# Grouped matmul forms in a feed-forward, and another order of loads and fills at a program's head

**Profiler page.** The page is one execution under the profiler, slowest core; times in us unless marked ns, Lnnn a source line. Parts: engine busy times, 40 slices in busy tenths (PEclk is TensorE's granted clock), DMA queues, the critical chain, the costliest instruction groups (busy, mean ns, idle before and its releaser), DMA issues.

```text
span 1990.7 us, 29507 instructions
## 1 busy us (share of the span) xinstructions
PE 1949.0 (98%) x10724; PEld 1673.6 (84%) x10724; DVE 1380.0 (69%) x1900; ACT 1137.5 (57%) x1682; POOL 55.8 (3%) x123
## 2 busy tenths in 40 slices
PE   7999999999999999999999998999999999999998
PEld 6888988888888878888888887788888888978887
DVE  5666676667766785666776677476667666767666
ACT  5555565555655565655465556555556555556553
POOL 2000000000100000000000000000000000000000
PEclk9999999999999999999999999999999999999999
DMA  6555534556555453455655543345555555535553
GB/s 209 189 188 196 170 127 148 191 190 196 177 192 190 153 177 120 148 190 190 205 175 190 190 152 125 101 145 189 190 177 187 190 189 169 180 117 169 190 190 116
DMA packets 242720, 342.31 MB, mean 172 GB/s; under 512 B 11981, under 2 KB 194906, under 8 KB 242650
## 3 DMA queue, kind: packets, MB, share of 16 engines
q1 hardware_dynamic: 242272, 341.34, 52.6%
q10 hardware_dynamic: 378, 0.02, 0.0%
HBM read 340.27 MB, written 1.05 MB: 171 GB/s over the span
## 4 chain that ended last, share of the span: by engine, by line
PE 90%; DVE 4%; ACT 4%; DMA 1%; issue 1%; SPq 0%; POOL 0%; POOLq 0%; DVEq 0%; ACTq 0%
PE psum L447 33%; PE psum L590 31%; PE psum L594 16%; PE psum L880 4%; DVE wlo L434 3%; ACT whi L420 2%; PE psum L478 1%; PE psum L845 1%; PE psum L922 1%; PE psum L1520 1%; PE psum L941 1%; PE psum L855 0%; DMA raw<-in_ffn_wi 0%; PE psum L1494 0%; PE psum L1190 0%
## 5 line engine op out<-in xcount | busy, mean ns | idle before, releaser
L590 PE MATMUL psum<-xT,whi 128*128 128x512 f32 x2816 | 724.9, 394 | 10.7 <-DVE wlo L434 10.7
L420 ACT ACTIVATE whi<-raw,gains 128x512 fp32r<-128x512 f32 (+2 forms) x900 | 571.3, 708 | 272.5 <-PE psum L590 197.3
L434 DVE SCALAR_TENSOR_TENSOR wlo<-raw,gains,whi 128x512 fp32r<-128x512 f32 (+2 forms) x900 | 611.7, 741 | 77.8 <-ACT whi L420 77.6
L590 PEld LDWEIGHTS psum<-xT,whi 128*128 128x128 f32 x2816 | 505.5, 189 | 102.9 <-DVE wlo L434 14.6
L594 PEld LDWEIGHTS psum<-xT,wlo 128*128 128x128 f32 x2816 | 385.7, 191 | 29.3 <-DVE xT L473 1.4
L594 PE MATMUL psum<-xT,wlo 128*128 128x256 f32 x2816 | 396.9, 283 | 0.1
L430 DVE TENSOR_TENSOR wlo<-raw,whi 128x2048 fp32r<-128x2048 f32 x100 | 229.1, 2291 | 91.1 <-ACT whi L416 91.1
L447 PE MATMUL psum<-whi,xT 128*128 128x512 f32 (+2 forms) x848 | 272.0, 390 | 9.4 <-DVE mix L1699 2.4
L703 DVE TENSOR_TENSOR gate_in_T<-psum,low 128x512 f32<-128x512 f32 x88 | 60.8, 691 | 288.4 <-ACT low L649 288.4
L447 PE MATMUL psum<-whi,hidT_hi 128*128 128x512 f32 x640 | 249.3, 390 | 0.0
L447 PE MATMUL psum<-wlo,hidT_hi 128*128 128x512 f32 x640 | 249.0, 389 | 0.0
(11 more groups left out here) (190 smaller groups left out, 1394.0 us busy)
## 6 DMA issues: line engine op xcount, KB each, us to landing
raw<-in_ffn_wi SPq DMA_DIRECT2D x352, 512.0 KB, 4.5
raw<-in_ffn_wo SPq DMA_DIRECT2D x176, 512.0 KB, 4.2
raw<-in_sb_w_in SPq DMA_DIRECT2D x48, 512.0 KB, 4.5
raw<-in_ml_w_in SPq DMA_DIRECT2D x24, 512.0 KB, 4.5
raw<-in_sb_w_out SPq DMA_DIRECT2D x16, 512.0 KB, 4.2
raw<-in_ml_w_out SPq DMA_DIRECT2D x8, 512.0 KB, 4.0
raw<-in_mla_w_out SPq DMA_DIRECT2D x8, 512.0 KB, 4.0
raw<-in_mla_w_in SPq DMA_DIRECT2D x4, 512.0 KB, 4.1
```

What stands on the lines that cost most here:

```text
L420: last = act.activation(whi[:, slot, r], raw[:, slot, r], ACT.Copy, scale=gain_col(p.gain + k))
L434: last = dve.scalar_tensor_tensor(wlo[:, slot, r], raw[:, slot, r], gain_col(p.gain + k), hi[:, r], op0=ALU.mult, op1=ALU.subtract)
L590: return pe.matmul(psum[:, 4 + blk, :], whi[:, slot, cols(k)], xT[:, 4 * part + k, :, :].rearrange("p a n -> p (a n)"), start=first, stop= ...
```

**Starting point.**

- time, median of 3 runs: 1992.4 us (1992.33 to 1996.11)
- the profiled execution: 1992.38 us, its span 1990.7 us, granted clock 0.998
- TensorE busy: 1949.0 us, 98% of the span
- VectorE, ScalarE busy: 1380.0 us (69%), 1137.5 us (57%)
- DMA: 342.31 MB, mean 172 GB/s
- chain that ended last: PE 90%, DVE 4%, ACT 4%, DMA 1%

**Task.**

```python
def rmsnorm(x, g):
    xf = x.astype(jnp.float32)
    y = xf * lax.rsqrt(jnp.mean(xf * xf, axis=-1, keepdims=True) + EPS)
    return (y * g.astype(jnp.float32)).astype(x.dtype)

def swiglu(x, wi, wo):
    gate, up = jnp.split(x @ wi, 2, axis=-1)
    return (jax.nn.silu(gate) * up) @ wo

def reference(...):
    h = x                                           # (1, 256, 1024) float32
    for i in range(DEPTH):                          # 4 layers; D_FF = 2816
        h = h + 0.5 * swiglu(rmsnorm(h, ln_ffn1[i]), ffn1_wi[i], ffn1_wo[i])
        u = rmsnorm(h, ln_mix[i])
        ...                                         # mix: one of three mixers, in turn
        h = h + mix
        h = h + 0.5 * swiglu(rmsnorm(h, ln_ffn2[i]), ffn2_wi[i], ffn2_wo[i])
    return rmsnorm(h, ln_final)
```

**Patch.** In the feed-forward, `up_block` is replaced by `up_both` and `up_rest`. Piece A does its 16 both matmuls and then its 16 rest, piece B its 16 rest and then its 16 both. The first piece of a feed-forward does so as well, with the wait for fill 3's split still ahead of block 3's first matmul. In the first chunk ScalarE and VectorE convert the second chunk's piece B earlier: ScalarE before the gate's work, VectorE between the sum of the up half and the product.

At the head, `x` is loaded on ScalarE's queue in four transfers by column halves, ahead of that queue's small ones; SyncE's queue loads the first piece by k tiles, each pair with a semaphore of its own. All four fills of `x` come ahead of the first piece, which is converted and multiplied by k tiles.

```diff
@@ -254,7 +254,10 @@
         h_done = sem("h_done")
         ssq_done = sem("ssq_done")
         rstd_done = sem("rstd_done")
-        x_loaded = sem("x_loaded")
+        x_loaded = [sem(f"x_loaded{nh}") for nh in range(HALVES)]
+        first_loaded = [sem(f"first_loaded{nh}") for nh in range(HALVES)]
+        first_hi = sem("first_hi")
+        first_lo = sem("first_lo")
         gains_loaded = sem("gains_loaded")
         par_loaded = sem("par_loaded")
         const_done = sem("const_done")
@@ -408,7 +411,7 @@
         def convert_act(act, p, m, c=0):
 
             slot = m % RING
-            act.wait_ge(raw_loaded[slot], 32 * (m // RING + 1) + 32 * c)
+            act.wait_ge(raw_loaded[slot], 32 * (m // RING + (slot > 0)) + 32 * c)
             if not isinstance(c, int) or m + 3 * c >= RING:
                 act.wait_ge(piece_used, m + 3 * c - (RING - 1))
             if p.gain is None:
@@ -435,6 +438,29 @@
                                                 op0=ALU.mult, op1=ALU.subtract)
             last.then_inc(lo_ready, 1)
 
+        def first_act(act, tiles):
+
+            p = piece_at(0)
+            for k in tiles:
+                if k % 2 == 0:
+                    act.wait_ge(first_loaded[k // 2], 32)
+                r = slice(k * p.cols, (k + 1) * p.cols)
+                act.activation(whi[:, 0, r], raw[:, 0, r], ACT.Copy,
+                               scale=gain_col(p.gain + k)).then_inc(first_hi if k < p.tiles - 1 else hi_ready, 1)
+
+        def first_dve(dve, tiles):
+
+            p = piece_at(0)
+            for k in tiles:
+                dve.wait_ge(*((first_hi, k + 1) if k < p.tiles - 1 else (hi_ready, 1)))
+                r = slice(k * p.cols, (k + 1) * p.cols)
+                dve.scalar_tensor_tensor(wlo[:, 0, r], raw[:, 0, r], gain_col(p.gain + k), whi[:, 0, r].bitcast(F32),
+                                         op0=ALU.mult, op1=ALU.subtract).then_inc(first_lo if k < p.tiles - 1 else lo_ready, 1)
+
+        def first_wait(pe, k):
+
+            pe.wait_ge(*((first_lo, k + 1) if k < piece_at(0).tiles - 1 else (lo_ready, 1)))
+
         def converts(eng, convert, *positions):
             for n in positions:
                 if n < n_pieces:
@@ -496,7 +522,7 @@
             if j:
                 pe.wait_ge(h_done, 4 * (j - 1) + g + 1)
             else:
-                pe.wait_ge(x_loaded, 16 * TT)
+                pe.wait_ge(x_loaded[g // 2], 16 * TT)
             fill_pe(pe, h, FILL_BANK[g], *GROUPS[g])
 
         def norm_split(eng, j, g):
@@ -506,12 +532,16 @@
         def norm_act(act, j):
             for g in range(4):
                 norm_split(act, j, g)
-                if j == 0 and g in (1, 2):
-                    converts(act, convert_act, g - 1)
-                if g >= 2:
-                    t = g - 2
+                if j == 0 and g % 2:
+                    first_act(act, (g - 1, g))
+                if j == 0 and g == 3:
+                    converts(act, convert_act, 1)
+                for t in (g - 2,) if j and g >= 2 else (0, 1) if g == 3 else ():
                     if j:
                         act.wait_ge(h_done, 4 * (j - 1) + 3 + t)
+                    else:
+                        act.wait_ge(x_loaded[0], 16 * TT)
+                        act.wait_ge(x_loaded[1], 16 * TT)
                     act.activation(y[:, t, :], h[:, t, :], ACT.Square, accum_out=ssq[:, t:t + 1]).then_inc(ssq_done, 1)
 
         def norm_dve(dve, j, scale):
@@ -536,11 +566,15 @@
             norm_split(dve, j, 1)
             if j:
                 residual(3)
+                norm_split(dve, j, 2)
+                converts(dve, convert_dve, subs[j].piece0 + 1)
+                norm_split(dve, j, 3)
             else:
-                converts(dve, convert_dve, 0)
-            norm_split(dve, j, 2)
-            converts(dve, convert_dve, subs[j].piece0 + 1)
-            norm_split(dve, j, 3)
+                first_dve(dve, (0, 1))
+                norm_split(dve, j, 2)
+                norm_split(dve, j, 3)
+                first_dve(dve, (2, 3))
+                converts(dve, convert_dve, 1)
 
         def first_piece(pe, j):
 
@@ -548,7 +582,10 @@
             p = piece_at(s.piece0)
             slot = s.piece0 % RING
             norm_fill(pe, j, 2)
-            pe.wait_ge(lo_ready, s.piece0 + 1)
+            if j:
+                pe.wait_ge(lo_ready, s.piece0 + 1)
+            else:
+                norm_fill(pe, j, 3)
             if s.kind == "sb":
                 pe.wait_ge(tr_read, q + 2)
                 m = turned_half(pe, s, 0, 0, 0)
@@ -556,12 +593,15 @@
                 m = turned_half(pe, s, 0, 0, 1)
             elif s.kind == "ffn":
                 pe.wait_ge(tr_read, q + 2)
-                up_block(pe, slot, 0, 0)
-                norm_fill(pe, j, 3)
-                up_block(pe, slot, 0, 1)
-                up_block(pe, slot, 0, 2)
+                up_both(pe, slot, 0, 0, None if j else lambda k: first_wait(pe, k))
+                if j:
+                    norm_fill(pe, j, 3)
+                up_both(pe, slot, 0, 1)
+                up_both(pe, slot, 0, 2)
                 pe.wait_ge(tr_read, q + 4)
-                m = up_block(pe, slot, 0, 3)
+                up_both(pe, slot, 0, 3)
+                for blk in range(4):
+                    m = up_rest(pe, slot, 0, blk)
             else:
                 for t in range(TT):
                     if t:
@@ -584,23 +624,21 @@
                 first_piece(pe, j)
 
 
-        def up_block(pe, slot, part, blk):
-
-            def both(k, first):
-                return pe.matmul(psum[:, 4 + blk, :], whi[:, slot, cols(k)], xT[:, 4 * part + k, :, :].rearrange("p a n -> p (a n)"),
-                                 start=first, stop=False, skip_group_check=True)
-
-            def rest(k, first):
-                return pe.matmul(psum[:, 4 + blk, 0:SEQ], wlo[:, slot, cols(k)], xT_hi[:, 4 * part + k, :],
-                                 start=first, stop=part == 1 and k == 3, skip_group_check=True)
-
-            def cols(k):
-                return slice(k * 2 * FC + blk * P, k * 2 * FC + (blk + 1) * P)
-
-            order = (both, rest) if blk % 2 == 0 else (rest, both)
-            for n, kind in enumerate(order):
-                for k in range(4):
-                    i = kind(k, part == 0 and n == 0 and k == 0)
+        def up_both(pe, slot, part, blk, ready=None):
+
+            for k in range(4):
+                if ready:
+                    ready(k)
+                i = pe.matmul(psum[:, 4 + blk, :], whi[:, slot, k * 2 * FC + blk * P:k * 2 * FC + (blk + 1) * P],
+                              xT[:, 4 * part + k, :, :].rearrange("p a n -> p (a n)"),
+                              start=part == 0 and k == 0, stop=part == 1 and k == 3, skip_group_check=True)
+            return i
+
+        def up_rest(pe, slot, part, blk):
+
+            for k in range(4):
+                i = pe.matmul(psum[:, 4 + blk, 0:SEQ], wlo[:, slot, k * 2 * FC + blk * P:k * 2 * FC + (blk + 1) * P],
+                              xT_hi[:, 4 * part + k, :], start=False, stop=False, skip_group_check=True)
             return i
 
         def ffn_pe(pe, s):
@@ -608,14 +646,22 @@
 
             def up(m, c, part, between=None):
                 pe.wait_ge(lo_ready, m + 3 * c + 1)
-                for blk in range(4):
-                    if part == 0 and blk % 2 == 0:
-                        pe.wait_ge(proj_read, 2 * b0 - 1 + blk // 2 + 2 * c)
-                    i = up_block(pe, m % RING, part, blk)
-                    if part and blk == 1:
-                        i.then_inc(proj_done, 1)
-                        if between:
-                            between()
+                if part == 0:
+                    for blk in range(4):
+                        if blk % 2 == 0:
+                            pe.wait_ge(proj_read, 2 * b0 - 1 + blk // 2 + 2 * c)
+                        up_both(pe, m % RING, 0, blk)
+                    for blk in range(4):
+                        i = up_rest(pe, m % RING, 0, blk)
+                else:
+                    for blk in range(4):
+                        up_rest(pe, m % RING, 1, blk)
+                    for blk in range(4):
+                        i = up_both(pe, m % RING, 1, blk)
+                        if blk == 1:
+                            i.then_inc(proj_done, 1)
+                            if between:
+                                between()
                 i.then_inc(piece_used, 1)
 
             def chunk(c):
@@ -681,12 +727,11 @@
                     up_low(c)
                     convert_act(act, ffn_piece(s, "B", c + 1), n0 + 3, c)
 
-            converts(act, convert_act, n0 + 2)
+            converts(act, convert_act, n0 + 2, n0 + 3)
             rows_act(act, s, 0)
             gate_low(0)
+            up_low(0)
             gate(0)
-            up_low(0)
-            converts(act, convert_act, n0 + 3)
             chunk(1)
```

(22 more changed lines are left out.)

**Predicted.** TensorE, busy in 98% of the span, was taken to bound the kernel. From 1992.4 us, grouping -5, earlier conversion -4, entries +10 and head -5 gave 1988 us, expected within 1979 to 1994.

**After the run.** About level: a run takes 0.18% less time than it did.

The changed kernel takes 1988.97 us (median of 11 runs, 1988.08 to 1991.74) against 1992.4 us before (median of 11, 1991.12 to 1996.11): a ratio of 0.9982, 95% interval 0.9974 to 0.9990.

The account below looks back on a forecast made before the run.

Parts of the forecast that it names:

- The loss at the entries: Entry of the seven later feed-forwards: TensorE stands 1.5 us before block 3 for fill 3's split; 10 us lost.
- The gain of grouping: Feed-forward chunks: three of four pairs of form changes vanish, about 0.06 us a chunk; 5 us saved over 88 chunks.
- The earlier conversion: First chunks: removes TensorE's wait of 0.5 to 0.6 us for the second chunk's piece B; 8 times, 4 us saved.
- The head: Kernel's start: second piece, bound by its own load and conversion, begins near 20 us, not 25.45; 5 us saved.

**Why the prediction was right.**

The kernel became 3.4 us faster, to 1988.97 us; 1988 had been forecast, as a loss between three gains. The main cause of so small an outcome is a new wait: at the entry of each of the seven later feed-forwards TensorE stands 1.4 us for VectorE's split of fill 3. With that split alone moved ahead of the conversion that stands before it, at these seven entries, and nothing else altered, the kernel took 1976.4 us, 12.6 us less.

- The loss at the entries was forecast from the order on VectorE: the split stands behind a conversion of 2.7 us, and grouping takes away the rest matmuls that had covered it; 1.5 us, seven times, 10 us. The profile has seven waits, 9.8 us in all, and two feed-forwards in a row come 1.7 us closer together without the wait (184.9 us in place of 186.6). Of the 0.3 us by which this is more than the recorded wait, 0.16 is the way an idle time is counted: from the recorded end of the matmul before, 0.39 us after its start, where the next could have started after 0.23. The term was slightly small: 12 us by that run.
- The gain of grouping was forecast as 0.06 us for each of 88 chunks, 5 us, from the steps in the old trace: 0.227 us for a both matmul, 0.230 behind rest, 0.12 for rest. The chunk went from 16.61 to 16.55 us. With the changes of form doubled by a one-word edit of the kernel before, the chunk took 16.69 us and the kernel 1997.75 us, so it is the number of changes that costs, about 0.02 us a pair. Behind a run of rest, the first five both matmuls step by 0.23 to 0.24 us and the later ones by 0.227. The weight loads change there too: at the first rest a load starts 0.22 us ahead of its matmul (64.44 against 64.66), at the next both matmul 0.12 us ahead (68.37 against 68.49). That the shorter lead is what slows the five is not shown. The Trainium skill, in "TensorE: Matmul & The Clock Gate", "Step-by-step: what each phase is for", says that TensorE pulls weight loads ahead of matmuls in flight while the matmuls keep their order; the trace agrees, with loads 0.12 to 0.22 us ahead.
- The earlier conversion was forecast to remove a wait of 0.5 to 0.6 us in each first chunk, 4 us. These waits are gone. But the term had the wrong meaning: with this conversion put back to its later place, and ScalarE's `up_low` behind the gate's work again, the kernel took 1999.4 us, 10 us more, because the grouped form then meets a second wait in each first chunk, 0.4 us beside the old one of 0.5, for the banks of blocks 2 and 3. As the entries stood, the change without this reordering was slower than the kernel before, by 7 us, in spite of the faster head; the reordering is a condition of the grouping and no gain by itself beyond the old waits. How much of the 10 us belongs to the conversion's place and how much to ScalarE's earlier `up_low` no run separates.
- The head was forecast to give 5 us, the second piece beginning near 20 us, bound by its own load and conversion. That step was wrong in its reason and a little in its size. With the head alone changed the kernel took 1986.5 us, 5.5 us less than before by the medians, and the second piece began 4.5 us earlier in its trace; in the changed kernel's own it began at 21.55 us. Its conversion was done at 18.98 us, so that its own load and conversion did not bind it. What held it was TensorE's own first piece: 14 matmuls at 0.47 us each, with a granted clock of 0.50, the lower level, up to 19.3 us. The old head ran its first matmuls at that pace too (four in 2.07 us, against 1.07 in a chunk), but the new one puts all 14 there. By an estimate from the steps, the low clock took about 14 x 0.2 = 2.8 us at the new head, against 4 x 0.2 for both and 12 x 0.09 for rest and fill matmuls, 1.9 us, at the old one: part of the earlier start was given back.

So the right time came from terms of about the right size, two of them (the earlier conversion and the head) with a reason that the runs corrected. The closeness is in part luck. By the runs, grouping gives 5 us, the old waits 5 (0.47 + 0.16 us, eight times), the head 4 to 4.5, and the entries cost 12: 2 to 3 us of gain where 4 had been forecast, and 3.4 were measured.

**What to carry to other kernels.**

When work is regrouped on a busy engine, look for the waits that the old order happened to cover: here 5 us of saved form changes cost 12 us at seven entries, and the remedy was the order of two instructions on another engine, not of the matmuls. A helper that serves several kinds of stages needs its order checked at each kind: the same swap gained 1.7 us at a feed-forward's entry and brought a wait of 1.3 us at three of the four mixers'. Undoing one part of a change that has several tells more than its size: a part with a small gain of its own can be what makes another part bearable.

**What the runs showed of the hardware.**

The small loads of the gains landed later with the new head, though they still stand ahead of the first weight piece on their queue: TensorE's first instruction, which waits for them, started at 5.06 to 6.13 us in the five traces with the new head (6.13 in the changed kernel), against 3.60 and 3.77 us in the two with the old one. The new head puts the large loads of `x` on the other queue and splits the first piece's load; no run tells which of the two does it.

The first piece's matmuls begin at the lower clock with either head. The view of stretches can hide this: the kernel before and the one with twice the changes of form have the same head and the same pace there, 2.07 us for the first four both matmuls, but the view gives a granted clock of 1.00 for the one and of 0.50 for the other (length of the stretch, busy time of TensorE, weight load, VectorE, ScalarE and GpSimd, granted clock, DMA share, GB/s):

```profile
17.00:19.00 2.00, 1.93 (x5) 1.54 (x6) 2.00 (x5) 1.30 (x3) 0.60 (x1) 1.00 0.31 81
```

```profile
17.00:19.00 2.00, 1.80 (x4) 1.49 (x5) 2.00 (x5) 1.43 (x3) 0.48 (x1) 0.50 0.24 64
```

The 1.00 stands where the trace holds no record of the clock yet. In the kernel before, the first record is one of the full clock and begins at 21.30 us; ahead of it both matmuls step by 0.43 us and rest matmuls by 0.21, and from 21.43 both matmuls step by 0.23. With the head alone changed, the same 14 matmuls of the first piece took 6.18 us; they step by 0.43 us up to 18.30 and by 0.22 from 18.57, and the first record begins at 18.36. So it is in all seven traces: the step falls where a record of the full clock begins, for the first piece at 16.9 to 19.3 us in the five with the new head and at 20.7 and 21.3 us in the two with the old. The low clock sets the pace there, and the second piece begins earlier or later (20.3 to 21.6 us) with the time at which it ends.

The latent-attention mixer varies from execution to execution with the granted clock. The same stretch of the profiles before, after, and with the head alone changed (columns as above):

```profile
1260.00:1280.00 20.00, 16.75 (x91) 13.96 (x92) 6.43 (x9) 9.57 (x23) 0.00 (x0) 0.91 0.17 54
```

```profile
1260.00:1280.00 20.00, 17.72 (x91) 14.61 (x90) 5.64 (x7) 7.19 (x19) 0.00 (x0) 0.87 0.17 53
```

```profile
1260.00:1280.00 20.00, 17.71 (x108) 15.20 (x107) 8.80 (x14) 9.26 (x29) 0.00 (x0) 1.00 0.17 53
```

From the last down piece ahead of this mixer to that of the feed-forward behind it the three took 303.71, 305.77 and 302.10 us, of which 0.4 us of the second is the longer feed-forward of the changed kernel. A difference of 2 to 3 us between two profiles of this kernel may thus be the clock in a stage that nobody touched; the intervals between feed-forwards, which agree to 0.05 us, are the better measure.
